# Local-attention projections and five of eight wide tiles accumulated together, slice by slice of x, in all eight PSUM banks

## Chip, cores and metric

One Trainium2 chip, all eight cores. Each core runs the same program on its own 128 query rows; nothing is exchanged between cores. The metric is device time in microseconds (us) of the slowest core. All arithmetic is float32; each product of the large projections is made of three TensorE passes (high by high, high by low, low by high), with each operand split into a high half (rounded by a copy on ScalarE) and a low half (the rest, by a subtraction on VectorE).

## What is computed

A transformer block on x of 1024 tokens by 1024 features. The part that matters here is the input projection and what uses its first columns:

```python
h = rms_norm(x, attn_norm[l])
proj = h @ w_in[l]
(nq, nkc, nvc, nks, nvs, nkw, nvw, ngate, hq, hf, hi, hg) = jnp.split(proj, split_at, axis=-1)
# nsa_mixer: q, k are rms-normalised per head of 64 and rotated;
kc, ks, kw = prep_k(kc), prep_k(ks), prep_k(kw)
vc, vs, vw = kv_heads(vc), kv_heads(vs), kv_heads(vw)
# compressed (kc, vc), selected (ks, vs) and window (kw, vw) attention, gated by ngate;
# hgrn2_mixer: a gated linear recurrence on hq, hf, hi, hg
x = x + jnp.concatenate([y_nsa, y_hg], axis=-1) @ w_out[l]
h = rms_norm(x, mlp_norm[l])
x = x + jnp.square(jax.nn.relu(h @ w_mlp_in[l])) @ w_mlp_out[l]
```

The row factor of `rms_norm` is not applied to x: the projections run on x times the gain, and each result is scaled by its row's root when it leaves PSUM. The root needs the sum of squares over all of x's 1024 features.

## The kernel before

x arrives transposed in `KC` = 8 slices of 128 features by 1024 tokens. A token tile is 128 tokens; there are `NT` = 8. Weights arrive as pairs of slices (512 KB; 280 KB for B) into a ring of `RAW1` = 4 raw buffers in the order `RAW_ORDER`, and are split into a ring of `RING1` = 5 slots; pair n lies in slot n % 5. A slot is reused when TensorE has counted its last use (`w_used` or `proj_full`, in `wait_used`); a raw buffer is reused when its low half is done (`wait_split`, on SP's queue). Every engine has its own instruction stream in program order, so an instruction that waits holds up all that stands behind it.

- Loop over x slices k (lines 659 to 667 on SP, 734 to 747 on ScalarE, 946 to 955 on VectorE): load, scale by the gain and round into `hT_high` (L731), subtract into `hT_low` (L937), square (L747), add the squares up (L944). B's pair k // 2 is split along with every other slice; A's four pairs are split after the loop.
- Block B, the "narrow" block (kw, vw and the 24 gate columns): `NW` = 5 token tiles of 256 columns (280 in the last) lie in PSUM banks 0 to 4. TensorE runs over slices outside and tiles inside, 15 matmuls per slice, as the slices arrive.
- Block A, the "wide" block (kc, ks, vc, vs; 512 columns): 8 token tiles, tile outside and slice inside, 24 matmuls each (`block_a`), in banks `A_BANKS` = 7, 6, 0, 1, 2, 3, 4, 7. After tile 0 come the 8 small matmuls of the row sums into bank 5 (L1331); after tile 3 the row roots are transposed into banks 5 and 6 (L1342).
- VectorE turns the row sums into roots (L960, `root_dve`). With them ScalarE empties B's banks (L754, L756, `b_out`) and half of each A tile (L766, `a_act`), VectorE the other half (L971, L972, `a_dve`). Tiles 2 to 6 of A reuse the banks that B leaves.
- VectorE's stream after the roots: A tiles 0 to 3, copy of the transposed roots (L1035), `prep("kw")` (head roots, gain and rotation: L982 to L1000), tile 4, `prep("k0")`, tiles 5 and 6, the low halves of four pairs `AFTER_A` (Q1 to Q3 and HF0), tile 7.
- The rest is a list `SCHEDULE`, drawn up once and followed by all engines: units of 24 matmuls (Q, HF, HQ, HI, HG; L1378) fill TensorE's time between stages of the attention ("pre": transposes of vc, kw, kc, ks, q, L1456; "hidden": compression; then 16 rounds of scores and values). The first entries are 11 matmuls of unit Q, then the vc transposes, which wait for all eight A tiles to have left PSUM. Output projection and MLP follow.

## Time and profile before

| | us |
|---|---|
| median of 3 runs | 408.55 (408.52 to 410.64) |
| profiled execution, time | 412.24 |
| profiled execution, span of the slowest core (core 1) | 410.4 |
| profiled execution, spans of all cores | 401.3 to 410.4 |
| TensorE busy on that core | 377.7 |
| VectorE busy | 270.6 |
| ScalarE busy | 187.7 |

The page of the profile describes one execution on its slowest core. PE is TensorE's matmuls, PEld its weight loads, DVE VectorE, ACT ScalarE, SP the queue that issues the large loads; L937 is line 937 of the kernel. A timeline has one line per instruction (or per run of like instructions, "x8"): start and length in us, engine, line, output and inputs, and in brackets how long the engine had been idle and who released it. A recorded matmul is longer than the distance to the next one, since matmuls are pipelined: distances between starts tell TensorE's rate. The granted clock is TensorE's share of full speed (2.4 GHz).

### The profile page before, as it was taken

What the parts mean: (1) busy time and instruction counts of PE and PEld (TensorE: products, weight loads), DVE (VectorE), ACT (ScalarE), POOL (GpSimd) and SP (SyncE); (2) the same over time, 40 slices, a digit from 0 to 9 for tenths busy, and PEclk for the clock granted to TensorE, in tenths of its full rate; (3) what the DMA queues carried; (4) which work ended last, traced back from release to release, by engine and by line L of the source; (5) the groups of instructions that cost most, each with busy time, mean ns of one, the idle gap of its engine ahead of it and who ended that gap; (6) DMA issues with size and microseconds to landing.
All of it is one profiled execution on the core that took longest, in us unless ns stands there. A gap on an engine that the chain in (4) does not pass through costs nothing.

```text
span 410.4 us, 5339 instructions; the slowest of 8 cores (401.3 to 410.4 us)
## 1 busy us (share of the span) xinstructions
PE 377.7 (92%) x1999; PEld 314.0 (77%) x1999; DVE 270.6 (66%) x503; ACT 187.7 (46%) x268; POOL 6.4 (2%) x16
## 2 busy tenths in 40 slices
PE   2788999996999999998999999998978998999996
PEld 2677888785878787886888988886855786888885
DVE  2896349778563656667545332328596999999971
ACT  4982411652143322255122121226655886889750
POOL 0000000000000000023000000000000000000000
...
DMA packets 17449, 60.50 MB, mean 147 GB/s; under 512 B 2064, under 2 KB 2448, under 8 KB 17424
## 3 DMA queue, kind: packets, MB, share of 16 engines
...
q10 hardware_dynamic: 288, 0.26, 0.2%
...
## 4 chain that ended last, share of the span: by engine, by line
PE 55%; DVE 14%; issue 2%; ACT 2%; DMA 1%; ACTq 0%
PE ps L1287 20%; PE ps L1378 19%; DVE v_low L504 7%; PE ps L1431 5%; PE ps L1415 3%; PE ps L1471 2%; PE ps L1510 2%; DVE w_low L504 1%; PE ps L1530 1%; DMA w_raw<-w_main 1%; ACT probs L863 1%; PE ps L1456 1%; ACT w_high L723 1%; PE ps L1520 1%; DVE hidden_rows L1267 1%
## 5 line engine op out<-in xcount | busy, mean ns | idle before, releaser
L504 DVE TENSOR_TENSOR v_low<-v_raw,v_high 128x1024 fp32r<-128x1024 f32 x68 | 79.4, 1216 | 0.7
L723 ACT ACTIVATE v_high<-v_raw 128x1024 fp32r<-128x1024 f32 x68 | 68.3, 1057 | 4.6 <-PE ps L1287 4.5
L863 ACT ACTIVATE probs<-ps,negmax 128x1024 f32<-128x1024 f32 (+2 forms) x24 | 16.9, 740 | 94.9 <-DVE negmax L1056 94.9
L1287 PE MATMUL ps<-w_high,hT_high 128*128 128x512 f32 (+2 forms) x104 | 38.0, 366 | 14.0 <-DVE hT_low L937 12.4
L504 DVE TENSOR_TENSOR w_low<-w_raw,w_high 128x1024 fp32r<-128x1024 f32 (+1 forms) x32 | 37.0, 1172 | 17.8 <-ACT w_high L723 17.4
L1378 PE MATMUL ps<-w_high,hT_high 128*128 128x512 f32 x88 | 36.5, 415 | 1.7 <-DVE w_low L504 1.7
L723 ACT ACTIVATE w_high<-w_raw 128x1024 fp32r<-128x1024 f32 (+1 forms) x32 | 31.6, 1006 | 12.8 <-DMA w_raw<-w_main 8.5
L1287 PE MATMUL ps<-w_low,hT_high 128*128 128x512 f32 (+2 forms) x104 | 36.9, 355 | 0.0
L1287 PE MATMUL ps<-w_high,hT_low 128*128 128x512 f32 (+2 forms) x104 | 36.9, 355 | 0.0
L1378 PE MATMUL ps<-w_low,hT_high 128*128 128x512 f32 x88 | 36.5, 414 | 0.0
L1378 PE MATMUL ps<-w_high,hT_low 128*128 128x512 f32 x88 | 35.6, 405 | 0.0
L1287 PEld LDWEIGHTS ps<-w_high,hT_high 128*128 128x128 f32 x104 | 20.2, 195 | 18.1 <-issue 11.1
L1056 DVE CUSTOM_DVE_ANT_0 ps<-ps,masks 128x1024 f32<-128x1024 f32 (+2 forms) x24 | 17.9, 774 | 23.3 <-PE ps L1287 23.2
L1287 PE MATMUL ps<-v_high,x1T_high 128*128 128x512 f32 x64 | 26.4, 412 | 2.0 <-DVE x1T_low L1239 1.9
L1378 PE MATMUL ps<-hT_low,w_high 128*128 128x512 f32 x64 | 26.9, 420 | 0.0
L1431 PEld LDWEIGHTS ps<-v_rows,probs_T 128*128 128x128 f32 x208 | 25.4, 191 | 1.7 <-issue 0.5
L1378 PE MATMUL ps<-hT_high,w_high 128*128 128x512 f32 x64 | 26.7, 417 | 0.0
L1378 PE MATMUL ps<-hT_high,w_low 128*128 128x512 f32 x64 | 25.9, 405 | 0.0
L1287 PE MATMUL ps<-v_high,x1T_low 128*128 128x512 f32 x64 | 25.5, 398 | 0.0
L1287 PE MATMUL ps<-v_low,x1T_high 128*128 128x512 f32 x64 | 25.4, 397 | 0.0
L1431 PE MATMUL ps<-v_rows,probs_T 128*128 128x65 f32 x208 | 25.0, 271 | 0.1
L1287 PE MATMUL ps<-v_high,hiddenT_high 128*128 128x512 f32 x64 | 25.0, 391 | 0.0
...
## 6 DMA issues: line engine op xcount, KB each, us to landing
...
```

The source lines that it names most:

```text
L504: eng.tensor_tensor(low[:, 0:w], raw[:, 0:w], high[:, 0:w].bitcast(F32), ALU.subtract).then_inc(lo, 1)
L723: copy = lambda o, i: act.activation(o, i, ACT.Copy)
L863: ins = act.activation(probs[:, c:c + w], SCORES[:, c:c + w], ACT.Exp, bias=negmax[:, 2 * i + n:2 * i + n + 1], scale=-1.0)
L1056: ins = dve.tensor_tensor_reduce(sv, sv, masks[:, m:m + w], -1.0, 3.0e38, ALU.add, ALU.min, negmax[:, 2 * r + n:2 * r + n + 1])
L1267: dve.tensor_tensor(hrow[:, u % 2, :], hrow[:, u % 2, :], hrow[:, u % 2, :], ALU.mult).then_inc(hrow_done, 1)
L1287: ins = nc.tensor.matmul(o, a[i], b[j], start=first and n == 0, stop=last and n == 2, skip_group_check=True)
L1378: ins = nc.tensor.matmul(o, a, b, start=s == 0, stop=s == UNIT_MM - 1, skip_group_check=True)
L1415: ins = nc.tensor.transpose(ps[0:keys, 4, n * P:(n + 1) * P], probs[:, c:c + keys], eye)
L1431: ins = nc.tensor.matmul(ps[:, 6, o:o + DK + 1], pT[0:keys, n // 4, n % 4 * P:(n % 4 + 1) * P], v, start=n == 0 or tiles[n - 1][3] != whic ...
L1456: ins = nc.tensor.transpose(ps[:, 4 + n // 4, n % 4 * P:(n % 4 + 1) * P], src, eye)
L1471: ins = nc.tensor.matmul(ps[:, HID_BANK[kv], 0:NG * CW - 1], raw1[c % RAW1][:, n % 8 * P:(n % 8 + 1) * P], pairs[:, kv, n % 8, :, :].rearr ...
L1510: ins = nc.tensor.matmul(ps[:, 7, h * P:(h + 1) * P], hk[:, h, :], (qf if i == 0 else hq)[:, h, :], start=True, stop=True, skip_group_chec ...
```

## The change

Loads: B and A pairs alternate in `RAW_ORDER`, and one raw load stands behind each x slice but the last. Splits: A's pair k // 2 is split in the slice loop too, ahead of the squares. Slots: A takes slots 0 to 3, B slots 4 and a sixth one, whose two halves lie where the row roots and the head squares are later. PSUM: B's five tiles lie in two and a half banks (0 to 2, two tiles in a bank), A's tiles 0 to 4 in banks 3 to 7. TensorE runs B's 15 matmuls and then 15 matmuls of A's tiles 0 to 4 for each slice. The row sums go into the free end of bank 2, in the last slice after tile 2; tile 5 follows in bank 0 when B's first two tiles have left it, then the transposes of the roots (banks 3 and 4), then tiles 6 and 7 in banks 1 and 2. VectorE copies the transposed roots after tile 3 as before. The first unit now waits for tile 5's evacuation, as it shares bank 0.

```diff
--- before.py
+++ after.py
@@ -71,7 +71,7 @@
 RING2, RAW2 = 8, 14
 
 
-RAW_ORDER = [("B", p) for p in range(4)] + [("A", p) for p in range(4)] + [("Q", p) for p in range(4)] \
+RAW_ORDER = [(kind, p) for p in range(4) for kind in "BA"] + [("Q", p) for p in range(4)] \
     + [("HF", p) for p in range(4)] + [("C", p) for p in range(4)] + [("HQ", p) for p in range(4)] \
     + [("HI", p) for p in range(4)] + [("HG", p) for p in range(4)] + [("O", p) for p in range(4)]
 
@@ -84,7 +84,21 @@
 PRES = ["vc", "kw", "kc", "ks", "q"]
 PRE_BANKS = {"vc": 1, "kw": 2, "kc": 1, "q": 1, "ks": 2}
 ROUNDS = 2 * NH
-A_BANKS = [7, 6, 0, 1, 2, 3, 4, 7]
+A_BANKS = [3, 4, 5, 6, 7, 0, 1, 2]
+FIRST_A = 5
+B_AT = [(0, 0), (0, 256), (1, 0), (1, 256), (2, 0)]
+SUMS_AT = (2, 288)
+
+
+def slot1(n):
+
+    if n in PAIRS["B"]:
+        return 4 + n % 2
+    return n - PAIRS["A"][0] if n in PAIRS["A"] else (n + 1) % RING1
+
+
+COUNT1 = [sum(slot1(m) == slot1(n) for m in range(n + 1)) for n in range(N1)]
+BEFORE1 = [max((m for m in range(n) if slot1(m) == slot1(n)), default=None) for n in range(N1)]
 
 
 def unit_pairs(idx):
@@ -299,9 +313,9 @@
 
 
     raw2 = [sb(f"v_raw_{i}", [P, 1024], F32, 4096 * (i // 2) + 32768 * (i % 2)) for i in range(RAW2)]
-    last_slot = W1_AT + 8192 * ((N1 - RING1) % RING1)
+    last_slot = W1_AT + 8192 * slot1(N1 - RING1)
     split2_at = [(RAW1_AT, RAW1_AT + 4096), (4096 * OWN, 32768 + 4096 * OWN), (last_slot, last_slot + 4096), (RAW1_AT + 8192, RAW1_AT + 12288)]
-    split2_at += [(a, a + 4096) for a in (W1_AT + 8192 * (n % RING1) for n in range(N1 - 4, N1))]
+    split2_at += [(a, a + 4096) for a in (W1_AT + 8192 * slot1(n) for n in range(N1 - 4, N1))]
     wh2 = [sb(f"v_high_{i}", [P, 1024], F32R, a) for i, (a, _) in enumerate(split2_at)]
     wl2 = [sb(f"v_low_{i}", [P, 1024], F32R, a) for i, (_, a) in enumerate(split2_at)]
 
@@ -318,6 +332,8 @@
     PROBS_AT, PT_AT, KDT_AT = take(4096), take(4096), take(4096)
     QROW_AT, HQ_AT, Y_AT, HST_AT = take(2048), take(2048), take(2048), take(2048)
 
+    wh1.append(sb("w_high_5", [P, 2 * BWID], F32R, R_AT))
+    wl1.append(sb("w_low_5", [P, 2 * BWID], F32R, T_AT))
     xraw = sb("x_raw", [P, KC, S], F32, F_AT)
     acc = sb("squares_sum", [P, S], F32, PROBS_AT)
     sqx = [sb(f"squares_{i}", [P, S], F32, a) for i, a in enumerate((PT_AT, QROW_AT))]
@@ -395,7 +411,7 @@
     x_loaded = [sem(f"x_loaded{k}") for k in range(KC)]
     c_loaded, r_loaded, m_loaded, t_loaded, xo_loaded = (sem(f"{n}_loaded") for n in ("constants", "rope", "masks", "tree", "x_own"))
     raw_loaded, raw2_loaded = ([sem(f"{n}_loaded{i}") for i in range(c)] for n, c in (("raw", RAW1), ("raw2", RAW2)))
-    hi1, lo1 = ([sem(f"{n}1_done{i}") for i in range(RING1)] for n in ("high", "low"))
+    hi1, lo1 = ([sem(f"{n}1_done{i}") for i in range(RING1 + 1)] for n in ("high", "low"))
     hi2, lo2 = ([sem(f"{n}2_done{i}") for i in range(RING2)] for n in ("high", "low"))
     w_used, proj_full = sem("w_used"), sem("proj_full")
     pool_set, table_loaded = sem("pool_set"), sem("table_loaded")
@@ -432,8 +448,8 @@
     def split_of(n):
 
         if n < N1:
-            i = n % RING1
-            return wh1[i], wl1[i], hi1[i], lo1[i], n // RING1 + 1
+            i = slot1(n)
+            return wh1[i], wl1[i], hi1[i], lo1[i], COUNT1[n]
         i, m = (n - N1) % RING2, n - N1
         return wh2[i], wl2[i], hi2[i], lo2[i], m // RING2 + 1
 
@@ -476,8 +492,8 @@
     def wait_slot(eng, n):
 
         if n < N1:
-            if n >= RING1:
-                wait_used(eng, n - RING1)
+            if BEFORE1[n] is not None:
+                wait_used(eng, BEFORE1[n])
         elif n - N1 in (0, 3):
             for k in (0, 1) if n == N1 else (2, 3):
                 wait_split(eng, PAIRS["O"][k])
@@ -656,15 +672,16 @@
                 else:
                     sp.dma_start(raw1[slot][:], w_main[PAIRS[kind][p] - 4]).then_inc(raw_loaded[slot], 16)
 
+            load_raw(0)
             for k in range(KC):
-                if k % 2 == 0:
-                    load_raw(k // 2)
                 if k == 0:
 
                     sp.dma_start(xraw[:, k, W0 * P:], xT[k][:, W0 * P:]).then_inc(x_loaded[k], 16)
                     sp.dma_start(xraw[:, k, 0:W0 * P], xT[k][:, 0:W0 * P]).then_inc(x_rest, 16)
                 else:
                     sp.dma_start(xraw[:, k, :], xT[k]).then_inc(x_loaded[k], 16)
+                if k < KC - 1:
+                    load_raw(k + 1)
             sp.dma_start(rope[:, :, :], c_rope).then_inc(r_loaded, 16)
             sp.dma_start(masks[:], c_masks.bitcast(BF16)).then_inc(m_loaded, 16)
             def load_raw2(n):
@@ -677,7 +694,7 @@
                 sp.dma_start(raw[:], w_main[n - 4]).then_inc(loaded, 16)
 
             o_first = RAW_ORDER.index(("O", 0))
-            for i in range(RAW1, o_first + 1):
+            for i in range(KC, o_first + 1):
                 load_raw(i)
                 if RAW_ORDER[i] == ("HG", 3):
                     sp.wait_ge(kd_done, HH)
@@ -742,22 +759,23 @@
                     ht_part(k, slice(0, W0)).then_inc(ht_high, 1)
                 else:
                     ht_part(k, slice(0, NT)).then_inc(ht_high, 1)
+                if k % 2 == 0:
+                    split_high(act, copy, PAIRS["A"][k // 2])
                 if k >= 3:
                     act.wait_ge(acc_step, k - 2)
                 act.activation((acc if k == 0 else sqx[k % 2])[:], xraw[:, k, :], ACT.Square).then_inc(sq_made, 1)
-            for n in PAIRS["A"]:
-                split_high(act, copy, n)
             split_high(act, copy, PAIRS["Q"][0])
             wait_root(act, "rows")
             for i in range(NW):
                 act.wait_ge(proj_full, i + 1)
-                act.activation(kk[:, KWT + i, :], ps[:, i, 0:P], ACT.Copy, scale=rstd(W0 + i)).then_inc(b_out, 1)
+                bank, c = B_AT[i]
+                act.activation(kk[:, KWT + i, :], ps[:, bank, c:c + P], ACT.Copy, scale=rstd(W0 + i)).then_inc(b_out, 1)
                 act.wait_ge(pool_set, 4)
-                act.activation(V[:, NT + i, :, 0:DK], ps[:, i, P:2 * P].rearrange("p (g d) -> p g d", g=NG), ACT.Copy,
+                act.activation(V[:, NT + i, :, 0:DK], ps[:, bank, c + P:c + 2 * P].rearrange("p (g d) -> p g d", g=NG), ACT.Copy,
                                scale=rstd(W0 + i)).then_inc(b_out, 1)
             act.wait_ge(half_done, 1)
 
-            act.activation(gates[:], ps[:, NW - 1, 2 * P:BWID], ACT.Tanh, scale=half_root[:]).then_inc(gates_out, 1)
+            act.activation(gates[:], ps[:, B_AT[-1][0], 2 * P:BWID], ACT.Tanh, scale=half_root[:]).then_inc(gates_out, 1)
             act.wait_ge(lb_step, 3)
             act.activation(lb[:, 2:4, :], lb[:, 2:4, :], ACT.Exp).then_inc(lb_exp, 1)
 
@@ -951,13 +969,14 @@
                     ht_part(k, slice(W0, NT)).then_inc(ht_win_low, 1)
                 dve.wait_ge(ht_high, k + 1)
                 ht_part(k, slice(0, W0 if k == 0 else NT)).then_inc(ht_low, 1)
+                if k % 2 == 0:
+                    split_low(dve, PAIRS["A"][k // 2])
                 if k >= 2:
                     add_squares(k - 1)
             add_squares(KC - 1)
-            for n in list(PAIRS["A"]) + [PAIRS["Q"][0]]:
-                split_low(dve, n)
+            split_low(dve, PAIRS["Q"][0])
             dve.wait_ge(sums_full, 1)
-            roots.mark(dve.tensor_copy(rt[:, 0, 0:NT], ps[:, 5, 0:NT]))
+            roots.mark(dve.tensor_copy(rt[:, 0, 0:NT], ps[:, SUMS_AT[0], SUMS_AT[1]:SUMS_AT[1] + NT]))
             roots.wait(dve)
             root_dve(dve, "rows")
             dve.tensor_scalar(half_root[:], rstd(OWN), 0.5, None, ALU.mult).then_inc(half_done, 1)
@@ -1029,10 +1048,9 @@
             dve.tensor_scalar(g0, g0, cst[:, C_VALID:C_VALID + 1], None, ALU.mult).then_inc(gates_ready, 1)
             for t in range(4):
                 evac_a(t)
-                if t == 3:
-                    for half in range(2):
-                        dve.wait_ge(R_full, half + 1)
-                        dve.tensor_copy(R[:, half * BW:(half + 1) * BW], ps[:, 5 + half, :]).then_inc(R_out, 1)
+            for half in range(2):
+                dve.wait_ge(R_full, half + 1)
+                dve.tensor_copy(R[:, half * BW:(half + 1) * BW], ps[:, 3 + half, :]).then_inc(R_out, 1)
             dve.wait_ge(r_loaded, 16)
             prep("kw")
             for t in range(4, NT - 1):
@@ -1300,49 +1318,52 @@
                 for i in range(NW):
                     w = BWID if i == NW - 1 else 2 * P
                     b = [x[:, k % 2 * BWID:k % 2 * BWID + w] for x in (h, l)]
-                    ins = three_passes(ps[:, i, 0:w], hT(k, W0 + i), b, k == 0, k == KC - 1)
+                    bank, c = B_AT[i]
+                    ins = three_passes(ps[:, bank, c:c + w], hT(k, W0 + i), b, k == 0 and c == 0, k == KC - 1)
                     if k == KC - 1:
                         ins.then_inc(proj_full, 1)
                 if k % 2 and k < KC - 1:
                     ins.then_inc(w_used, 1)
+                n = PAIRS["A"][k // 2]
+                if k % 2 == 0:
+                    wait_split(pe, n)
+                if k == 0:
+                    pe.wait_ge(ht_low, 1)
+                for t in range(FIRST_A):
+                    if k == KC - 1 and t == FIRST_A - 2:
+                        pe.wait_ge(acc_step, KC - 1)
+                        pe.wait_ge(pool_set, 2)
+                        bank, c = SUMS_AT
+                        for i in range(NT):
+                            ins = nc.tensor.matmul(ps[:, bank, c + i:c + i + 1], acc[:, i * P:(i + 1) * P], ones[:], start=True, stop=True,
+                                                   skip_group_check=True)
+                        ins.then_inc(sums_full, 1)
+                    ins = three_passes(ps[:, A_BANKS[t], :], hT(k, t), blk(n, k % 2), k == 0, k == KC - 1)
+                    if k == KC - 1:
+                        ins.then_inc(proj_full, 1)
 
             def block_a(t):
-                if t in (2, 3, 4, 5, 6):
-                    pe.wait_ge(b_out, 2 * A_BANKS[t] + 2)
-                    if A_BANKS[t] == NW - 1:
-                        pe.wait_ge(gates_out, 1)
-                elif t == 7:
-                    pe.wait_ge(a_act, 1)
-                    pe.wait_ge(a_dve, 2)
+                pe.wait_ge(b_out, (4, 8, 10)[A_BANKS[t]])
+                if A_BANKS[t] == B_AT[-1][0]:
+                    pe.wait_ge(gates_out, 1)
                 for k in range(KC):
                     n = PAIRS["A"][k // 2]
-                    if t == 0 and k % 2 == 0:
-                        wait_split(pe, n)
                     ins = three_passes(ps[:, A_BANKS[t], :], hT(k, t), blk(n, k % 2), k == 0, k == KC - 1)
                     if t == NT - 1 and k % 2 and k < KC - 1:
                         ins.then_inc(w_used, 1)
                 ins.then_inc(proj_full, 1)
 
-            block_a(0)
-
-            pe.wait_ge(acc_step, KC - 1)
-            pe.wait_ge(pool_set, 2)
-            for t in range(NT):
-                ins = nc.tensor.matmul(ps[:, 5, t:t + 1], acc[:, t * P:(t + 1) * P], ones[:], start=True, stop=True)
-            ins.then_inc(sums_full, 1)
-            block_a(1)
-            block_a(2)
-            block_a(3)
+            block_a(FIRST_A)
 
             wait_root(pe, "rows")
             pe.wait_ge(a_act, 2)
             pe.wait_ge(a_dve, 4)
             pe.wait_ge(c_loaded, 16)
             for t in range(NT):
-                ins = nc.tensor.transpose(ps[:, 5 + t // 4, t % 4 * P:(t % 4 + 1) * P], rstd(t).to_broadcast([P, P]), eye)
+                ins = nc.tensor.transpose(ps[:, 3 + t // 4, t % 4 * P:(t % 4 + 1) * P], rstd(t).to_broadcast([P, P]), eye)
                 if t % 4 == 3:
                     ins.then_inc(R_full, 1)
-            for t in range(4, NT):
+            for t in range(FIRST_A + 1, NT):
                 block_a(t)
 
             def unit_out(idx):
@@ -1360,8 +1381,8 @@
                     if idx >= 2:
                         unit_out(idx - 2)
                     else:
-                        pe.wait_ge(a_act, 3 + idx)
-                        pe.wait_ge(a_dve, 6 + 2 * idx)
+                        pe.wait_ge(a_act, FIRST_A + 1 + idx)
+                        pe.wait_ge(a_dve, 2 * (FIRST_A + 1 + idx))
                 if kind == "HF":
                     h, half = divmod(u, 2)
                     pair = PAIRS["HF"][h]
@@ -1392,8 +1413,9 @@
                     pe.wait_ge(exp_done, r)
                 else:
                     pe.wait_ge(pre_dve, pre_count("q", 1))
-                    pe.wait_ge(a_act, 6)
-                    pe.wait_ge(a_dve, 12)
+                    pe.wait_ge(a_act, NT)
+                    pe.wait_ge(a_dve, 2 * NT)
+                    pe.wait_ge(R_out, 2)
                     pe.wait_ge(cmp_dve, 2)
                 c0, spans = (0, (BW, BW)) if r % 2 == 0 else (NT * P, (BW, WIN - BW))
                 for b, w in enumerate(spans):
```

## Rows read from the trace of the kernel before

**Rows 1.** Page: its head, and the chain that ended last, by engine.

```profile
span 410.4 us, 5339 instructions; the slowest of 8 cores (401.3 to 410.4 us)
...
PE 55%; DVE 14%; issue 2%; ACT 2%; DMA 1%; ACTq 0%
```

**Rows 2.** Stretches, core 1: length; busy PE, PEld, DVE, ACT, POOL; clock; DMA.

```profile
32.00:78.50 46.50, 46.44 (x217) 38.78 (x218) 29.08 (x91) 12.35 (x26) 0.00 (x0) 1.00 0.23 58
```

**Rows 3.** Waits, 0 to 110 us: total, times, longest.

```profile
PE ps L1287 <- DVE hT_low L937: 12.4, 8, 7.8
...
PE ps L1287 <- DVE w_low L504: 1.5, 1, 1.5
```

**Rows 4.** Timeline of VectorE: start, length, what, [idle before it <- releaser].

```profile
30.79 4.63 DVE L504 TENSOR_TENSOR w_low<-w_raw,w_high 128x1024 fp32r<-128x1024 f32 x4
...
39.52 0.17 DVE L960 COPY roots<-ps 128x8 f32<-128x8 f32 x1 [1.48 <-PE ps L1331]
...
46.70 0.35 DVE L971 TENSOR_SCALAR vc_rows<-ps,roots 128x128 f32<-128x128 f32 x1
...
47.22 0.34 DVE L971 TENSOR_SCALAR vc_rows<-ps,roots 128x128 f32<-128x128 f32 x1
...
58.30 0.81 DVE L982 TENSOR_REDUCE roots<-head_squares 128x10 f32<-128x640 f32 x1
...
65.07 1.21 DVE L982 TENSOR_REDUCE roots<-head_squares 128x16 f32<-128x1024 f32 x1
...
72.89 0.35 DVE L971 TENSOR_SCALAR vc_rows<-ps,roots 128x128 f32<-128x128 f32 x1
...
81.23 0.34 DVE L972 TENSOR_SCALAR v_rows<-ps,roots 128x128 f32<-128x128 f32 x1
```

**Rows 5.** Timeline of TensorE, after the wide block's fourth tile.

```profile
55.80 1.03 PE L1342 MATMUL ps<-constants,roots 128*128 128x128 f32 x8
...
78.48 0.39 PE L1378 MATMUL ps<-w_high,hT_high 128*128 128x512 f32 x1
...
81.72 1.07 PE L1456 MATMUL ps<-constants,vc_rows 128*128 128x128 f32 x8 [0.59 <-DVE v_rows L972]
...
97.62 1.94 PE L1456 MATMUL ps<-constants,k_rows 128*128 128x128 f32 x8 [3.11 <-DVE k_rows L1000]
...
99.78 0.63 PE L1378 MATMUL ps<-hT_low,w_high 128*128 128x512 f32 x1
...
102.77 0.63 PE L1378 MATMUL ps<-hT_high,w_low 128*128 128x512 f32 x1
```

**Rows 6.** Timeline of ScalarE.

```profile
10.16 1.15 ACT L731 ACTIVATE hT_high<-x_raw,constants 128x1024 fp32r<-128x1024 f32 x1 [0.77 <-DMA x_raw<-xT]
...
42.92 0.38 ACT L756 ACTIVATE v_rows<-ps,roots 128x128 f32<-128x128 f32 x1
...
86.33 1.06 ACT L723 ACTIVATE w_high<-w_raw 128x1024 fp32r<-128x1024 f32 x1 [0.89 <-DMA w_raw<-w_main]
```

**Rows 7.** Timeline of TensorE, the narrow block and the row sums.

```profile
12.68 0.39 PE L1287 MATMUL ps<-w_high,hT_high 128*128 128x256 f32 x1 [1.34 <-DVE hT_low L937]
...
15.59 0.35 PE L1287 MATMUL ps<-w_high,hT_high 128*128 128x256 f32 x1 [0.82 <-DVE hT_low L937]
...
17.36 0.28 PE L1287 MATMUL ps<-w_high,hT_low 128*128 128x280 f32 x1
...
37.64 1.84 PE L1331 MATMUL ps<-ones,squares_sum 128*128 128x1 f32 x16
39.35 0.47 PE L1287 MATMUL ps<-w_high,hT_high 128*128 128x512 f32 x1
```

**Rows 8.** Stretch of core 1, of core 5, and TensorE's timeline on core 5.

```profile
97.60:104.00 6.40, 6.38 (x21) 5.41 (x22) 4.65 (x16) 2.15 (x5) 0.00 (x0) 0.55 0.00 1
...
97.60:104.00 6.40, 6.40 (x51) 6.04 (x50) 5.76 (x23) 1.42 (x4) 0.00 (x0) 1.00 0.01 3
...
95.62 1.06 PE L1456 MATMUL ps<-constants,k_rows 128*128 128x128 f32 x8 [1.79 <-DVE k_rows L1000]
```

## Prediction

> **What bounds the kernel now.** I read the page's head and the list of its releasers first: the profiled execution took 412.24 us, of which the slowest core's span is 410.4 us, so 1.84 us lie around it, and TensorE holds 55% of the chain that ended last [rows 1]. The table of stretches comes next, since an average over 410 us says little of one stage. From 32.0 to 78.5 us TensorE is busy for 46.44 of 46.50 us while VectorE is busy for 29.08 [rows 2]: the wide block is bound by TensorE. Ahead of it TensorE starves. The table of waits charges 12.4 us to the low halves of hT, 7.8 of them before its first matmul, so 4.6 us inside the narrow (local-attention) block, and the wide block begins 1.5 us late [rows 3]. That is the 6 us that the change is aimed at.
>
> Then I ask what stands behind the wide block. VectorE forms the row roots as soon as the sums of squares are there (39.52 us), scales tiles out of PSUM from 46.70 us, and then runs two long head-normalisation chains: kw from 58.30, k0 from 65.07 to 72.89; four weight splits and the last wide tile (81.23) follow [rows 4]. TensorE passes from the wide block to the first unit at 78.48 and needs that last tile for the vc transposes at 81.72, where it idled 0.59 us for it [rows 5]. So at 81.7 us the two engines are almost level: TensorE has 0.6 us of slack. Whoever moves the roots later pays for it here.
>
> **Part 1, the order of the loads.** A's first load now stands where the load of x slice 1 stood, with the same 512 KB, so it should land when that did: slice 1's scaled copy started on landing at 10.16 us [rows 6]. The copy of A's first pair into its high half takes 1.06 us (the row at 86.33), the subtraction that follows is 4.63/4 = 1.16 us [rows 4, 6]: TensorE may start A's tiles at about 12.4 us. The later x slices are each moved behind one more load of 512 KB. SP's queue now also waits for A's first low half before x slice 5, for B's second before slice 6 and for A's second before slice 7; behind those waits stand only these loads, the rope table and the masks. ScalarE's copy of B's fourth pair now waits until TensorE is done with B's second (its slot is shared), at about 28 us; behind it stand slices 6 and 7 of x. Nothing of this reaches the end, because TensorE's own pace is now slower than the data's. VectorE finished all of x and began on the four A splits at 30.79 us, 35.4 in all [rows 4]; the same work in another order ends at 34 to 37 us, and TensorE wants slice 7 only at about 49.
>
> **Part 2, eight banks.** One slice now costs TensorE a narrow part, 15 matmuls from 15.59 to 17.36 plus 0.13 = 1.90 us, and five wide tiles. Four whole tiles of 24 matmuls ran between the transposes (55.80, 0.85 us of starts) and 78.48, so one is (78.48 - 56.65)/4 = 5.46 us, and 15 of its matmuls are 3.41 us [rows 5, 7]. From 12.4 us: 8 x 3.41 + 7 x 1.90 + 1.71 for the row sums (37.64 to 39.35) = 42.3, so the five tiles end at 54.7 us without a gap, and the sums, which stand ahead of the last two tiles' 6 matmuls, end at 54.7 - 1.4 = 53.3 us [rows 7]. At 37.6 us only one wide tile was done before; the same matmuls in all, but **the sums move from 39.35 to 53.3 us, 14.0 us later**.
>
> **Part 3, the sixth tile's bank.** It lies in bank 0, which is free when ScalarE has emptied two narrow tiles. Before, the second of these ended at 42.92 + 0.38 = 43.3, 3.95 us after the sums [rows 6, 7]; now 57.3. TensorE idles from 54.7 to 57.3, 2.6 us, a wait that was not there. Then tile 5 to 62.7, the root transposes 0.9 to 63.6, and tiles 6 and 7 (banks 1 and 2, emptied by then) to 74.5 us. That is 4.0 us ahead of 78.48. As a check: the 6.1 us of waits in the opening [rows 3] are short by some 0.15 us each, as a recorded matmul ends 0.28 us after its start and the next could start at 0.13 [rows 7], so 7.4 in all; 2.6 go to the new wait and 1.1 to slice 0, whose wide part waits for its load (11.34 to 12.4): 3.7 us, near enough.
>
> **Part 4, what follows on VectorE.** All of it hangs on the sums. Its first evacuation moves from 46.70 to 60.7; four tiles that used to arrive one by one are all there and take 4 x 0.53 (46.70 to 47.22 for one), to 62.8. The first half of the root rows is transposed at about 63.2; two copies of 0.6 each end at 64.4, where kw's chain starts (58.30 before). kw and tile 4: 65.07 - 58.30 = 6.77, to 71.2. k0: 72.89 - 65.07 = 7.82, to 79.0. Tiles 5 and 6 to 80.1. Four splits at 1.16, not held back by TensorE now, to 84.7. Tile 7, 0.6, to 85.3, against 81.57 (the start of its second half at 81.23 and 0.34) [rows 4]. So VectorE, with over 10 us of idle time ahead of the sums in the new order, ends **3.7 us later**, and TensorE, done with the wide block at 74.5, has only the unit's first 11 matmuls to do. These wait for tile 5's evacuation (79.6, as the bank is shared) and for a split at about 81. The vc transposes start at 81.72 + 3.7 = 85.4 us.
>
> Behind this point each step is released by the one before: the loads of the HF weights by the same splits, which end 0.3 us nearer or farther from tile 7 than before, the q unit by TensorE, k1's chain by the kw transposes. I find no wait on anything older that could absorb 3.7 us. The renamed slots in the later rings and the removed or added waits on the row-root copy ask for things long done: nothing, at most 0.1 us.
>
> **The clock.** On this core TensorE idled 3.11 us before 97.62, and then 97.60 to 104.00 was granted 0.55, that is nearly all at 1.2 GHz: starts 0.427 us apart (99.78 to 102.77, 7 steps) against 0.2275 [rows 5, 8]. Nine such matmuls cost 1.8 us and the eight transposes 1.94 - 1.07 = 0.87 more: 2.7 us an episode. On core 5 the idle ahead of the same transposes (95.62) was 1.79 us, and the same stretch was granted 1.00 [rows 8]. The new order idles TensorE for about 5 us (74.5 to 79.6), so the clock falls; its 11 matmuls are covered by VectorE, whatever their speed. What counts is whether the clock is back at 85.4. It could be (no cost) or not (2.7): I take 1.2, a little nearer to none, since the 11 matmuls run from 79.6 to about 84.3 and so warm the engine up, though not without gaps.
>
> The section "HAM oscillation" of the Trainium skill's page "TensorE: Matmul & The Clock Gate" says that waits between bursts of matmuls put the array back to half rate, so that each burst begins cold. By that rule the new wait ahead of tile 5 would cost a further 2.7 us. The rows do not settle it: 2.6 us lies between the 3.11 that fell and the 1.79 that did not.
>
> **Sum.** 3.7 + 1.2 = 4.9 us: 415.3 us for the span, 417.1 for such an execution. The profiled execution was 3.7 us above the median; against the median of 408.55 the forecast is 408.55 + 4.9 = 413.5 us.
>
> **Rivals.** *Cold at tile 5 too.* The clock falls in the 2.6 us wait on the slowest core. Tile 5's end gates the root rows, those VectorE's whole chain, so all 2.7 us pass through: 416.2 us. For it: 2.6 is near 3.11, and the slowest of eight cores is taken. Against: 1.79 did not do it.
>
> *Absorbed.* k1's wait shrinks on the slow cores as on core 5 (3.11 to 1.79 idle, and no cold stretch): 1.3 + 2.7 = 4.0 back, 408.2 to 409.5 us. It needs the HF loads, for which ScalarE waited 0.89 us at 86.33 [rows 6], to land sooner beside the splits that release them; the denser splits speak against it, since they bunch four loads.
>
> *Faster.* VectorE's preparation stays hidden, and the end moves with TensorE: 408.55 - 4.0 = 404.6 us. It decides only if VectorE's chain is done within the 2.5 us of the 11 matmuls after 74.5, at 77.0; my chain ends at 85.3, 8.3 us too late. It would need the sums at about 45 us, or waits of the old chain which I counted as work.
>
> *The slices do not run together.* If x arrives slower than I say, TensorE waits in each slice and the sums go later, microsecond by microsecond: with 3 us more, 416.5 to 419. Against: TensorE needs a slice each 5.3 us, and the data came each 3 us.
>
> **Chances.** Forecast 0.42, cold at tile 5 0.28, absorbed 0.12, faster 0.12, slices starved 0.06. A measurement of this kernel tells about 0.5% (2.0 us) from no change. Slower by more: 0.76; within: 0.12; faster: 0.12. The range: below, the forecast without a cold stretch (412.25) less 1.5 us for slack not seen in the chain, 410.8; above, both cold stretches, 408.55 + 3.7 + 2.7 + 2.7 = 417.7. It holds the first two cases and part of the last. The likeliest case's own range is 410.8 to 415.
>
> **What would show it.** Right: wide tiles from about 12.4 us without gaps; the sums' last matmul near 53; an idle of 2 to 3 us ahead of tile 5; TensorE idle about 5 us from 74 to 80, released by VectorE's evacuation; kw's chain at 64, the vc transposes at 85 to 86. Wrong: the vc transposes at or before 82, TensorE idle in each slice, or kw's chain started before 60.

## The result, and the profile after

The changed kernel takes 1.0159 times the time of the kernel before (95% interval 1.0103 to 1.0215): on 408.55 us that is 415.0 us, or 412.8 to 417.3. In some executions of most versions the cores of one or both dies run at a lower clock and the time is some per cent longer: the ratios compare undisturbed ones (three of six here, at 415.31 to 417.88 us; the plain median of all six is 424.77), and the profiles of sums_kw_early and f3_kw_early are of disturbed ones, so that their marks in the table below are rough. The profiled execution took 417.88 us, against 412.24 [rows 1]; its slowest core spans 416.1 us against 410.4, and the mean of the eight cores' spans is 411.4 us against 405.7: about 5.7 us by each of these three counts.

The page of after: its head, TensorE's busy time, and the chain that ended last.

```profile
span 416.1 us, 5338 instructions; the slowest of 8 cores (407.5 to 416.1 us)
...
PE 379.8 (91%) x1999; PEld 315.8 (76%) x1999; DVE 270.3 (65%) x503; ACT 187.5 (45%) x268; POOL 6.4 (2%) x16
...
PE 54%; DVE 15%; issue 3%; ACT 2%; DMA 1%; ACTq 0%
```

The shares of the chain hardly differ from [rows 1]; again the stretch has to be read, not the average. The waits of after, 0 to 110 us, on core 5 (us in total, times, longest):

```profile
DVE roots L979 <- PE ps L1338: 11.9, 1, 11.9
...
PE ps L1305 <- DVE hT_low L955: 7.6, 1, 7.6
...
PE ps L1399 <- issue: 5.2, 1, 5.2
...
PE ps L1478 <- DVE k_rows L1019: 3.7, 1, 3.7
...
PE ps L1305 <- ACT v_rows L774: 2.4, 1, 2.4
```

The waits for low halves within the narrow block are gone: of 12.4 us in eight waits [rows 3] one is left, that before the first matmul. VectorE now idles 11.9 us for the row sums, and TensorE has two waits it did not have, 2.4 and 5.2 us. TensorE's timeline on that core shows where:

```profile
11.72 0.79 PE L1305 MATMUL ps<-w_high,hT_high 128*128 128x512 f32 x1 [0.48 <-DVE w_low L520]
...
51.10 1.84 PE L1338 MATMUL ps<-ones,squares_sum 128*128 128x1 f32 x16
...
56.80 0.53 PE L1305 MATMUL ps<-w_high,hT_high 128*128 128x512 f32 x1 [2.36 <-ACT v_rows L774]
57.14 0.62 PE L1305 MATMUL ps<-w_low,hT_high 128*128 128x512 f32 x1
...
63.98 1.03 PE L1363 MATMUL ps<-constants,roots 128*128 128x128 f32 x8
...
81.13 0.77 PE L1399 MATMUL ps<-w_high,hT_high 128*128 128x512 f32 x1 [5.19 <-issue]
...
86.75 1.07 PE L1478 MATMUL ps<-constants,vc_rows 128*128 128x128 f32 x8 [1.32 <-DVE v_rows L991]
...
103.28 1.94 PE L1478 MATMUL ps<-constants,k_rows 128*128 128x128 f32 x8 [3.73 <-DVE k_rows L1019]
```

The sums start at 51.10, not 37.64 us [rows 7]; the first unit waits from 75.9 to 81.13, where TensorE used to pass on at 78.48 without a wait; the vc transposes start at 86.75, not 81.72 [rows 5]. VectorE's timeline on the same core gives the reason for both:

```profile
52.99 0.17 DVE L979 COPY roots<-ps 128x8 f32<-128x8 f32 x1 [11.86 <-PE ps L1338]
...
60.15 0.35 DVE L990 TENSOR_SCALAR vc_rows<-ps,roots 128x128 f32<-128x128 f32 x1
...
64.62 1.29 DVE L1053 COPY row_roots<-ps 128x512 f32<-128x512 f32 x2 [2.31 <-PE ps L1363]
65.82 0.81 DVE L1001 TENSOR_REDUCE roots<-head_squares 128x10 f32<-128x640 f32 x1
...
72.61 1.21 DVE L1001 TENSOR_REDUCE roots<-head_squares 128x16 f32<-128x1024 f32 x1
...
80.69 0.34 DVE L991 TENSOR_SCALAR v_rows<-ps,roots 128x128 f32<-128x128 f32 x1
...
81.46 4.62 DVE L520 TENSOR_TENSOR w_low<-w_raw,w_high 128x1024 fp32r<-128x1024 f32 x4
86.00 0.35 DVE L990 TENSOR_SCALAR vc_rows<-ps,roots 128x128 f32<-128x128 f32 x1
```

From 64.62 us on VectorE has no gap until tile 7 is out at 86.60 us. Tile 5's bank, which the first unit needs, is emptied at 81.03 (80.69 and 0.34), and 81.13 follows. This is the chain of [rows 4]: it starts 13.5 us later (52.99 against 39.52) and ends 5 us later, with most of its old waits gone.

Next the stretches of core 5 and then of core 1 (length; busy PE, PEld, DVE, ACT, POOL; granted clock; DMA share; GB/s).

```profile
54.00:64.00 10.00, 7.64 (x27) 5.72 (x27) 5.28 (x28) 5.41 (x18) 0.00 (x0) 0.83 0.00 1
79.00:87.00 8.00, 4.55 (x14) 3.42 (x14) 7.47 (x16) 0.68 (x1) 0.00 (x0) 0.79 0.32 85
87.00:97.00 10.00, 10.00 (x52) 8.39 (x51) 7.69 (x12) 6.32 (x11) 0.00 (x0) 1.00 0.92 264
...
104.00:112.00 8.00, 8.00 (x42) 7.07 (x41) 6.16 (x22) 2.15 (x5) 0.00 (x0) 0.73 0.00 1
```

```profile
54.00:64.00 10.00, 7.64 (x36) 6.01 (x37) 6.13 (x33) 5.40 (x18) 0.00 (x0) 1.00 0.00 1
79.00:87.00 8.00, 4.77 (x16) 3.63 (x17) 7.25 (x15) 1.06 (x1) 0.00 (x0) 0.79 0.39 110
...
104.00:112.00 8.00, 8.00 (x60) 7.46 (x59) 7.25 (x26) 2.26 (x6) 0.00 (x0) 1.00 0.11 13
```

Each wait is a place where the clock may fall from 2.4 to 1.2 GHz. Behind the 5.2 us wait it fell on both cores, behind the 2.36 us wait on core 5 and not on core 1; from 87 to 97 us it was back on both; behind the kc transposes (104 to 112 us) core 5 lost it again.

### The profile page after: what moved, and what is told of

Its sections match the earlier page's. It is cut to its first block, busy times and chain, and to the rows that moved or that the text cites. A ratio compares the mean times of both kernels' runs of the same rounds, so it can differ in the third digit from the quotient of the medians.

```text
span 416.1 us, 5338 instructions; the slowest of 8 cores (407.5 to 416.1 us)
## 1 busy us (share of the span) xinstructions
PE 379.8 (91%) x1999; PEld 315.8 (76%) x1999; DVE 270.3 (65%) x503; ACT 187.5 (45%) x268; POOL 6.4 (2%) x16
## 4 chain that ended last, share of the span: by engine, by line
PE 54%; DVE 15%; issue 3%; ACT 2%; DMA 1%; ACTq 0%
PE ps L1305 19%; PE ps L1399 18%; DVE v_low L520 7%; PE ps L1453 5%; PE ps L1437 3%; PE ps L1493 2%; PE ps L1532 2%; DVE w_low L520 2%; DMA w_raw<-w_main 1%; PE ps L1552 1%; ACT probs L881 1%; PE ps L1478 1%; ACT w_high L740 1%; PE ps L1542 1%; DVE hidden_rows L1285 1%
## 5 line engine op out<-in xcount | busy, mean ns | idle before, releaser
L1399 PE MATMUL ps<-w_high,hT_high 128*128 128x512 f32 x88 | 37.9, 430 | 6.9 <-issue 5.2
L1305 PE MATMUL ps<-w_low,hT_high 128*128 128x512 f32 (+2 forms) x104 | 37.9, 365 | 0.0
L1305 PE MATMUL ps<-w_high,hT_low 128*128 128x512 f32 (+2 forms) x104 | 37.8, 363 | 0.0
L1399 PE MATMUL ps<-w_low,hT_high 128*128 128x512 f32 x88 | 37.4, 425 | 0.0
L1399 PE MATMUL ps<-w_high,hT_low 128*128 128x512 f32 x88 | 36.7, 417 | 0.0
L1305 PEld LDWEIGHTS ps<-w_high,hT_high 128*128 128x128 f32 x104 | 20.8, 200 | 13.8 <-issue 7.6
L1399 PEld LDWEIGHTS ps<-w_high,hT_high 128*128 128x128 f32 x88 | 17.2, 196 | 12.4 <-issue 7.4
## 6 DMA issues: line engine op xcount, KB each, us to landing
x_raw<-xT SPq DMA_DIRECT2D x7, 512.0 KB, 11.9
```

Source lines behind the costliest of these rows:

```text
L1305: ins = nc.tensor.matmul(o, a[i], b[j], start=first and n == 0, stop=last and n == 2, skip_group_check=True)
L1399: ins = nc.tensor.matmul(o, a, b, start=s == 0, stop=s == UNIT_MM - 1, skip_group_check=True)
```

## The experiments

**The theory.** VectorE's chain, which starts with the row sums, sets the start of the vc transposes; what follows is shifted with them. **The rival.** The half-rate stretches, which the new waits bring, are the loss, and the chain's delay is small or absorbed. Both lines can be read in one table: three marks and the span of each kernel, as means over the eight cores of its profiled execution (us); "rest", that span less the start of the vc transposes; the mean span over all comparable executions, with their number and, in brackets, that of the kernel before beside them on the same chip; and the ratio of times to the kernel before, from comparable executions.

| kernel | sums | kw's chain | vc transposes | mean span | rest | mean span, comparable | ratio (95%) |
|---|---|---|---|---|---|---|---|
| before | 37.7 | 58.4 | 81.8 | 405.7 | 323.9 | 404.0, 404.6, 404.2 on three chips | 1 |
| after | 51.6 | 65.3 | 86.2 | 411.4 | 325.2 | 410.9 (3) | 1.0159 (1.0103 to 1.0215) |
| f3 | 40.8 | 56.7 | 77.6 | 400.9 | 323.3 | 401.3 (9) [404.0] | 0.9974 (0.9926 to 1.0021) |
| f1 | 36.5 | 58.9 | 82.4 | 404.5 | 322.1 | 405.2 (10) [404.0] | 1.0069 (1.0036 to 1.0103) |
| sums_early | 44.2 | 62.0 | 82.9 | 406.7 | 323.8 | 406.1 (7) [404.0] | 1.0058 (1.0027 to 1.0090) |
| kw_out_before | 37.2 | 57.8 | 81.3 | 405.2 | 323.9 | 405.2 (1) [404.6] | none |
| kw_out_after | 51.3 | 65.0 | 81.1 | 404.1 | 323.0 | 404.1 (1) [404.6] | none |
| clock_filled | 51.7 | 64.9 | 85.8 | 408.1 | 322.3 | 408.5 (7) [404.6] | 1.0049 (0.9994 to 1.0104) |
| kw_early_alone | 50.8 | 59.7 | 83.9 | 409.1 | 325.2 | 409.2 (2) [404.2] | 1.0141 (1.0064 to 1.0217) |
| sums_kw_early | 44.6 | 56.4 | 80.6 | – | – | 403.8 (6) [404.6] | 1.0004 (0.9953 to 1.0054) |
| f3_kw_early | 41.0 | 50.0 | 75.6 | – | – | 397.2 (2) [404.0] | 0.9833 (0.9766 to 0.9901) |
| f3_kw_again | 40.0 | 49.0 | 74.6 | 398.1 | 323.5 | 398.2 (5) [404.2] | 0.9891 (0.9832 to 0.9949) |
| f3_kw_kc_filled | 41.0 | 50.0 | 75.6 | 397.8 | 322.2 | 397.5 (6) [404.2] | 0.9815 (0.9772 to 0.9859) |
| kc_filled_before | 37.2 | 57.9 | 81.3 | 403.9 | 322.6 | 403.7 (12) [404.2] | 0.9991 (0.9953 to 1.0028) |

The profiled execution of the kernel before was one of its slower ones: its mean span of 405.7 us lies 1.1 to 1.7 us above the kernel's comparable executions. Differences of the mean span are therefore best read in the column of comparable executions.

**f3: three wide tiles in the slices instead of five.** Tiles 3 and 4 have banks of their own and run before the root transposes.

```diff
-FIRST_A = 5
+FIRST_A = 3
...
-                pe.wait_ge(b_out, (4, 8, 10)[A_BANKS[t]])
+                if A_BANKS[t] < 3:
+                    pe.wait_ge(b_out, (4, 8, 10)[A_BANKS[t]])
...
-            block_a(FIRST_A)
+            for t in range(FIRST_A, 5):
+                block_a(t)
...
```

> The changed kernel with three wide tiles in the slices instead of five; tiles 3 and 4 run whole behind them, and the root rows are transposed after tile 4. Theory (VectorE's chain from the row sums to the last wide tile sets the vc transposes): two tiles fewer per slice put the end of the sums 2 x 5.5 = 11 us earlier, near 42 us against 50 to 53 of the changed kernel; the wait ahead of tile 5 goes; kw's chain starts near 58 us, as before the change; the vc transposes at 79 to 80 us and the time 1 to 2.5 us below the kernel before (0.994 to 0.998). Rival (the loss is TensorE at half rate after its new waits): there is no long wait left, so no episode, and the time is that of the kernel before less the 4 us that TensorE gained in the opening (0.990). Rival (loads interleaved with x cost the time): the loads are the same as in the changed kernel, so the loss stays (1.014).

Measured 0.9974 (0.9926 to 1.0021), within the expected 0.994 to 0.998, with the vc transposes at 77.6 us where 79 to 80 was expected. Here are the row sums and the vc transposes of f3 on core 3, its slowest:

```profile
41.77 1.84 PE L1338 MATMUL ps<-ones,squares_sum 128*128 128x1 f32 x16
...
78.60 1.94 PE L1480 MATMUL ps<-constants,vc_rows 128*128 128x128 f32 x8 [2.59 <-DVE v_rows L991]
```

The sums come 3.1 us later than before, yet the vc transposes 4.2 us earlier: the opening is as dense as in after, and the two banks free of ScalarE cover the wait ahead of tile 5. The mean span falls by 2.7 us over comparable executions (401.3 against 404.0), the slowest core's time by about 1 us: the transposes take 1.94 instead of 1.07 us after a 2.6 us wait on six of the eight cores, so a part of the gain is likely lost to the clock. The loads and splits are those of after, so they are not after's loss (that rival had 1.014). Chain and clock are not told apart by this run: with the late sums, both waits that followed from them went too, and the clock rival's price of 0.990 supposed that no long wait was left, while one of 2.6 us was.

**f1: one wide tile in the slices.** The sums move to tile 0.

```diff
-FIRST_A = 5
+FIRST_A = 1
...
-                    if k == KC - 1 and t == FIRST_A - 2:
+                    if k == KC - 1 and t == 0:
...
```

> The changed kernel with one wide tile in the slices; tiles 1 to 3 follow, then the transposes of the roots, then tiles 4 to 7: the load order, the splits in the slice loop and the bank layout of the change, with almost the old order of TensorE. Theory: sums end near 38 to 40 us as before the change, vc transposes at 81 to 83 us, time that of the kernel before (0.998 to 1.004). Rival (interleaved loads and splits cost the time): 1.010 to 1.014.

Measured 1.0069 (1.0036 to 1.0103), above the expected 0.998 to 1.004. The sums stand at 36.5 and the vc transposes at 82.4, hardly other than before. With one tile a slice TensorE is again faster than the data (core 6, its slowest):

```profile
14.22 0.58 PE L1305 MATMUL ps<-w_high,hT_high 128*128 128x256 f32 x1 [1.08 <-DVE hT_low L955]
...
27.02 0.38 PE L1305 MATMUL ps<-w_high,hT_high 128*128 128x256 f32 x1 [0.63 <-DVE hT_low L955]
...
35.93 2.08 PE L1338 MATMUL ps<-ones,squares_sum 128*128 128x1 f32 x16 [0.38 <-DVE squares_sum L962]
```

Of the 0.7%, 1.2 us are in the mean span of comparable executions (405.2 against 404.0), and the slowest core lies 4.5 us above that mean, against 3.0 in the kernel before. The vc transposes, 0.6 us later, explain half of the first part. The cores' mean clock was 0.990 against 0.9945; that this is the cause of the rest is argued, and a small cost of the interleaved loads isn't excluded, as the interval ends just inside that rival's range.

**sums_early: after with the row sums one slice earlier.** The sums' bank is shared with a narrow tile, so they are added onto it, the last narrow slice waits until the roots have read them, and ScalarE waits for all narrow tiles.

```diff
-                    if k == KC - 1 and t == FIRST_A - 2:
+                    if k == KC - 2 and t == 0:
...
+                if k == KC - 1:
+                    pe.wait_ge(root_step, 1)
...
-                act.wait_ge(proj_full, i + 1)
+                act.wait_ge(proj_full, NW)
```

> The changed kernel, five tiles in the slices, with the row sums at the start of the wide part of slice 6 instead of near the end of slice 7; the narrow part of slice 7 waits for their copy, and ScalarE empties the narrow banks when all five tiles are done. Theory: sums end near 42 to 44 us, 9 us earlier; the wait ahead of tile 5 goes; VectorE meets the wide tiles at 54 us instead of 60, so kw's chain starts near 61.5 (65.8 in the changed kernel) and the vc transposes at 82 to 83: 4 us less than the changed kernel, 1.000 to 1.004 of the kernel before. Rival (the clock): also removes the wait ahead of tile 5 but not the one ahead of the first unit, so at most 1.5 us less than the changed kernel (1.011). Rival (five tiles in the slices cost time by themselves): 1.014.

Measured 1.0058 (1.0027 to 1.0090), against an expected 1.000 to 1.004. The sums start 7.3 us earlier than in after, the vc transposes 3.3 us, where 82 to 83 was expected and 82.9 came. The wait ahead of tile 5 is gone, and the one ahead of the first unit is not (core 2):

```profile
78.50 0.77 PE L1401 MATMUL ps<-w_high,hT_high 128*128 128x512 f32 x1 [5.18 <-issue]
...
84.12 1.07 PE L1480 MATMUL ps<-constants,vc_rows 128*128 128x128 f32 x8 [1.28 <-DVE v_rows L991]
```

Only the place of the sums differs, and the waits that this brings. The clock rival allowed at most 1.5 us less than after, which leaves 1.011 or more, and the interval ends at 1.0090. So it is shown that most of after's loss comes from the late sums. How much of it passes through the vc transposes and how much through the half-rate start of tile 5, which went too, this run does not tell. The 0.2% beyond what was expected is not explained.

**kw_out_before and kw_out_after: 5 us of VectorE's chain taken out of either kernel.** The roots, gain and rotation of kw's heads are left out; two small copies stand in their place. Both kernels compute something else in kw.

```diff
                 dve.wait_ge(sq_summed, i + 1)
+                if part == "kw":
+                    dve.tensor_copy(rt[:, 3, a:b], rt[:, 0, a:b]).then_inc(root_done, 1)
+                    dve.wait_ge(root_done, ROOTS.index(part) + 1)
+                    dve.tensor_copy(rt[:, 3, a:b], rt[:, 0, a:b]).then_inc(prep_done, 1)
+                    dve.wait_ge(prep_done, i + 1)
+                    return
                 root_dve(dve, part)
```

> The kernel before with kw's head roots, gain and rotation left out on VectorE (two short copies stay), about 6 us of its work between 58.3 and 64.5 us. Theory: before the change this work lies under TensorE's wide block; the four weight splits ahead of the last wide tile are held by TensorE's release of the slots, not by VectorE, so the vc transposes stay at 81 to 82 us and the time stays (0.997 to 1.001). Rival (VectorE's busy time counts in both kernels alike): 6 us less, 0.985.

> The same work left out of the changed kernel. Theory: there it is on the path. The last wide tile leaves 5 to 6 us earlier, until TensorE's release of the slots in its last tile (about 76 us) and the splits behind it hold again; vc transposes at 80 to 81.5 us against 86.2, TensorE's wait ahead of its first unit falls from 5.2 us to 0 or 1, time 0.997 to 1.004 of the kernel before: 5 to 7 us for work that cost nothing before. Rival (the clock, or the loads, cost the time): 1.012 to 1.016, as without the edit.

Only one execution of each was comparable (412.62 and 408.19 us; the kernel before had 407.06 to 413.08, in the median 409.9), too few for an interval, so the two are read by the trace. In the kernel before the vc transposes move from 81.8 to 81.3, in the changed one from 86.2 to 81.1: 0.5 against 5.1 us. The mean span falls by 0.5 and by 7.3 us. The slowest core of each, kw_out_before first:

```profile
75.48 5.31 DVE L504 TENSOR_TENSOR w_low<-w_raw,w_high 128x1024 fp32r<-128x1024 f32 x4 [1.32 <-ACT w_high L723]
...
81.46 1.07 PE L1462 MATMUL ps<-constants,vc_rows 128*128 128x128 f32 x8 [0.59 <-DVE v_rows L972]
```

```profile
83.45 1.78 PE L1484 MATMUL ps<-constants,vc_rows 128*128 128x128 f32 x8 [2.59 <-DVE v_rows L991]
```

As far as one execution of each tells, the same cut is free in one kernel and worth all of the loss in the other. Before, the chain had slack: without kw's work VectorE merely waits for its next inputs, here 1.32 us for the high halves that its four splits need. After, it has none. The cut also shortens TensorE's wait ahead of the first unit from 5.2 to 0.4 us, so a gain by the clock is in the 7.3 us too.

**clock_filled: after with TensorE kept busy in its two new waits.** Matmuls with zero weights are added onto tile 4 ahead of tile 5, and 20 matmuls write a bank that is free ahead of the first unit. The result is the same; the waits on the other engines stay.

```diff
+                    if k == KC - 1 and t == FIRST_A - 1:
+                        pe.wait_ge(pool_set, 3)
+                        for _ in range(3):
+                            ins = nc.tensor.matmul(ps[:, A_BANKS[t], :], zero[:].to_broadcast([P, P]), xraw[:, 0, 0:BW],
+                                                   start=False, stop=True, skip_group_check=True)
...
+            pe.wait_ge(a_act, 3)
+            pe.wait_ge(a_dve, 6)
+            for _ in range(20):
+                nc.tensor.matmul(ps[:, 5, :], HT_H[:, 0, 0, :], HT_H[:, 0, 0:4, :].rearrange("p k c -> p (k c)"),
+                                 start=True, stop=True, skip_group_check=True)
```

> The changed kernel with matmuls that compute nothing in TensorE's two new waits: three of float32 with zero weights added to tile 4 ahead of tile 5, and twenty 128x512 ones into an emptied bank ahead of the first unit. Theory: the vc transposes stay at 86 us, since VectorE sets them; only the slow start of tile 5 on some cores goes (1.5 us on three of eight), so 1.010 to 1.016. Rival (the clock): the engine runs at 2.4 GHz through both places and most of the loss goes: 1.000 to 1.006.

Measured 1.0049 (0.9994 to 1.0104): in the rival's range, and below the 1.010 to 1.016 that the chain theory gave. The vc transposes moved only 0.4 us, as that theory said. Core 5, the filler and what follows, and its stretches:

```profile
53.42 2.74 PE L1345 MATMUL ps<-x_raw,zero 128*128 128x512 f32 x6
55.95 0.50 PE L1305 MATMUL ps<-w_high,hT_high 128*128 128x512 f32 x1
56.28 0.39 PE L1305 MATMUL ps<-w_low,hT_high 128*128 128x512 f32 x1
```

```profile
54.00:64.00 10.00, 10.00 (x45) 7.36 (x44) 6.40 (x27) 5.42 (x18) 0.00 (x0) 1.00 0.00 1
79.00:87.00 8.00, 5.41 (x27) 4.02 (x26) 7.53 (x11) 3.04 (x6) 0.00 (x0) 1.00 0.65 215
...
97.00:112.00 15.00, 12.60 (x94) 11.53 (x94) 11.38 (x39) 4.50 (x11) 0.00 (x0) 1.00 0.25 87
```

Tile 5 starts at full rate, and so does the stretch behind the kc transposes on this core. So the rival is partly right: about 1% of the time of the slowest core hangs on the clock (1.0159 against 1.0049, with intervals that only just touch), and most of it doesn't pass through the vc transposes; the rest falls from 325.2 to 322.3 us in the table. This run is also the one that parts the two causes. Over its comparable executions the mean granted clock was 0.993, as in the kernel before on the same chip (0.993; after had 0.984), and the mean span was still 3.8 us longer (408.5 against 404.6), about what the vc transposes are late (4.0 us). By the mean over the cores, then, the chain costs about 4 us and the clock 2.4 (410.9 against 408.5, on different chips). By the slowest core the chain alone costs 2.0 us (-0.2 to 4.3), which leaves the clock the larger part; these intervals are too wide to fix the shares.

**kw_early_alone: after with kw's chain ahead of the evacuations.** kw needs nothing but the narrow tiles and the roots. It is put first on both engines, and the root transposes, with their copies, last.

```diff
-            for t in range(4):
-                evac_a(t)
-            for half in range(2):
-                dve.wait_ge(R_full, half + 1)
-                dve.tensor_copy(R[:, half * BW:(half + 1) * BW], ps[:, 3 + half, :]).then_inc(R_out, 1)
             dve.wait_ge(r_loaded, 16)
             prep("kw")
+            for t in range(4):
+                evac_a(t)
             for t in range(4, NT - 1):
                 evac_a(t)
                 if t == 4:
                     prep("k0")
+                    for half in range(2):
+                        dve.wait_ge(R_full, half + 1)
+                        dve.tensor_copy(R[:, half * BW:(half + 1) * BW], ps[:, 3 + half, :]).then_inc(R_out, 1)
...
```

> The changed kernel with kw's chain ahead of wide tiles 0 to 3 and the root rows transposed after tile 6; five tiles in the slices and the row sums in their late place. Theory: VectorE has no idle time behind the late sums that the chain could fill, except some 2.3 us ahead of the root-row copy, so kw starts at 60, the last wide tile leaves at 84.5 and the vc transposes start near 84.7 (86.2 in the changed kernel): 1.5 us, 1.010 to 1.013. The 5 us that the same edit brings beside early sums cannot be had here. Rival (the order of VectorE's chain is what counts, not the place of the sums): 1.000 to 1.003.

Measured 1.0141 (1.0064 to 1.0217), from two comparable executions. kw's chain starts at 59.7 us, as expected, and the vc transposes come 2.3 us earlier (83.9, with 84.7 expected), yet the time can't be told from after's: the chain still starts from sums that came 13 us late, and both new waits are there, on core 3, the slowest:

```profile
57.85 0.50 PE L1305 MATMUL ps<-w_high,hT_high 128*128 128x512 f32 x1 [2.36 <-ACT v_rows L774]
...
79.70 0.62 PE L1400 MATMUL ps<-w_high,hT_high 128*128 128x512 f32 x1 [2.69 <-issue]
```

**sums_kw_early: both of these edits in one kernel.**

> Five tiles in the slices, the row sums in slice 6, and kw's chain ahead of wide tiles 0 to 3; root rows transposed after tile 6. Theory: kw's chain starts near 55 us, when the narrow banks are emptied; the last wide tile leaves at 78.5 to 80; vc transposes near 79.5 and the time 0.990 to 0.996, between three tiles with kw early (0.983) and three tiles without (0.997). Rival (five tiles in the slices cost time by themselves): not under 1.004.

Measured 1.0004 (0.9953 to 1.0054), against an expected 0.990 to 0.996: the vc transposes stood at 80.6, a microsecond later than expected, and the wait ahead of the first unit was still about 2.5 us. The interval ends just above the 1.004 of the rival that five tiles cost time by themselves, so that rival stays possible. It repairs the change and gains nothing over the kernel before.

**f3_kw_early and f3_kw_again: f3 with kw's chain first,** the same kernel on two chips.

> Three tiles in the slices, and kw's chain ahead of the evacuation of wide tiles 0 to 3 on both engines (it needs only the narrow tiles); the root rows are transposed after tile 6 and copied after k0's chain. Theory: kw's chain fills VectorE's idle time from about 51 us, the last wide tile leaves at 76 to 77, the vc transposes at 76 to 77.5, and the time is 4 to 6 us below the kernel before (0.985 to 0.991): faster than both kernels. Rival (TensorE's order alone counts): no better than f3.

> Three tiles in the slices with kw's chain early, once more in more rounds, beside the one with filled wait. Theory: 0.981 to 0.988 of the kernel before. Rival (the 0.983 came of two undisturbed runs by chance): above 0.993.

Measured 0.9833 (0.9766 to 0.9901, from two comparable executions) on the one and 0.9891 (0.9832 to 0.9949, from five) on the other. Both are faster than before; the first is a little under the 0.985 to 0.991 expected of it, the second a little above its 0.981 to 0.988. The vc transposes start at 75 us and wait 0.59 us, TensorE being the bound again.

**f3_kw_kc_filled and kc_filled_before: seven matmuls ahead of the kc transposes,** where TensorE waits for k0's rows, in the last kernel and in the kernel before.

```diff
+                    if i == "kc":
+                        for _ in range(7):
+                            nc.tensor.matmul(ps[:, 2, :], HT_H[:, OWN, 0, :], HT_H[:, OWN, 0:4, :].rearrange("p k c -> p (k c)"),
+                                             start=True, stop=True, skip_group_check=True)
```

> Three tiles in the slices, kw's chain early, and the same seven matmuls ahead of the kc transposes. Theory: vc transposes at 75.5 us as without them, no half-rate stretch behind the kc transposes, time 0.976 to 0.983, 1 to 3 us under the version without them beside it on the same chip. Rival: no difference to the version without them.

> The kernel before with seven 128x512 matmuls that compute nothing (1.6 us, into an emptied bank) in TensorE's wait ahead of the kc transposes, which is 1.8 us on three cores and 2.2 to 3.1 on the others, five of which then ran 3 to 6 us at half rate. Theory on the clock: the wait left is 0.2 to 1.5 us, the half-rate stretch behind it goes on all cores, and the slowest core ends 1.5 to 3 us earlier: 0.993 to 0.997. Rival (the half rate has no part in the slowest core's time): 0.999 to 1.001.

f3_kw_kc_filled measured 0.9815 (0.9772 to 0.9859), within the expected 0.976 to 0.983: 401.90 us, from 401.31 to 403.55, the best kernel here. The filler lies where the slowest core of f3_kw_again waited 3.08 us. That core first, then the slowest of the filled kernel:

```profile
90.52 1.94 PE L1481 MATMUL ps<-constants,k_rows 128*128 128x128 f32 x8 [3.08 <-DVE k_rows L1019]
```

```profile
89.01 1.75 PE L1470 MATMUL ps<-hT_high 128*128 128x512 f32 x7
91.31 1.06 PE L1485 MATMUL ps<-constants,k_rows 128*128 128x128 f32 x8 [0.55 <-DVE k_rows L1019]
```

In the kernel before the same filler gave 0.9991 (0.9953 to 1.0028), where 0.993 to 0.997 was expected: no effect is shown, and the rival's 0.999 to 1.001 is what came. Its transposes, too, took 1.06 or 1.07 us on every core, but the time of the slowest core hardly moved. Between 0.9891 and 0.9815 the intervals overlap a little, so the 0.8% of this filler is likely and not certain.

## Why the prediction was right, and where it missed

The forecast was 413.5 us, in a range from 410.8 to 417.7; 415.0 came. The main mechanism held, late sums that delay VectorE's chain and with it the vc transposes. The closeness of the total is in part luck, as the term for the clock was put where nothing was lost, and the clock cost time elsewhere. Step by step:

- **The opening (parts 1 and 2): held.** Wide tiles from 11.72 us (12.4 forecast), no gap after, the sums' start at a mean of 51.6 us and their end 1.7 us later at 53.3. Two errors cancel in that: the wide tiles began 0.8 us early in the mean of the cores, and up to ten of the first wide matmuls ran at half rate, which costs about 1 us in the mean (last section). ScalarE's copy of B's fourth pair came at 28.32 us on core 5, as forecast, and up to 1.8 us later on cores 1 to 3.
- **The wait ahead of tile 5 (part 3): held,** 2.36 us against 2.6. What follows it did not: tile 5 and its half-rate start took 7.03 to 7.19 us up to the root transposes on cores 4, 5 and 6, and 5.57 us on the other five.
- **VectorE's chain (part 4): right in mechanism, 0.7 us short.** kw's chain at a mean of 65.3 (64.4 forecast), the vc transposes 4.4 us later, not 3.7. The sum of VectorE's own work was right (20.9 us from kw's chain to the vc transposes, 21.0 forecast); the start of it was late mostly by tile 5's slow stretch, 1.5 us on three cores of eight, 0.6 in the mean.
- **The clock (the term of 1.2 us): put in the wrong place.** I asked whether the clock is back at the vc transposes. It was, on seven of eight cores: the transposes took 1.07 us (1.32 on core 2), and on cores 1 and 5 87 to 97 us was granted 1.00. The term there is close to 0. The clock took its share elsewhere: 1.5 us behind the 2.36 us wait on three cores, and behind the wait for the kc transposes on five, with waits of 3.08 to 3.73 us. The first is the rival "cold at tile 5 too", which I gave 0.28: it came true on three cores, the slowest among them, at 1.5 us instead of 2.7, since about eight of tile 5's matmuls lose 0.2 us each and the transposes behind it run at full rate. By the time alone forecast and rival (413.5 and 416.2 us) can't be told apart, as both lie within 412.8 to 417.3. The section "HAM oscillation" of the Trainium skill's page "TensorE: Matmul & The Clock Gate" describes bursts of matmuls parted by waits for loads, each of which begins at half rate. Behind the 5.2 us wait the trace agrees on all eight cores (79 to 87 us was granted 0.61 to 0.79); behind the 2.36 us wait, shorter than those of that section, it does on three and not on the other five.
- **The rest, behind the vc transposes: 1.3 us more in the mean span (325.2 against 323.9), where I had none but the clock.** Over comparable executions it is nearer to 2 us: mean spans less the same marks give 324.7 us after and 322.2 to 322.9 before. clock_filled, at the clock of the kernel before, has 322.7 by that count and 322.3 in the table, so the clock is the cause as far as means tell; no single row carries all of it.
- **The rivals.** "Absorbed" fell: kc's wait grew (3.1 us in the mean of the cores, 2.4 before), and no later wait took up the 4.4 us. "Faster" fell at the step I had named, as VectorE's chain ended at 86.6, not at 77.0 us. "Slices starved" fell: no wait between 12 and 54 us on core 5.

The sum was 4.9 us and 5.7 came in the profiled execution, about 6.5 (4.2 to 8.8) by the ratio. In the mean over the cores the chain makes up about 4 of it, and the clock the remainder, 2.4 us by clock_filled against my 1.2. For the slowest core the filler gave back more, 1.1% or 4.5 us, with wide intervals. One likely reason, which no run tests, is that the time is that of the slowest of eight cores, each of which may or may not be cold at each wait.
